# Fewer dots in one loop and more in the next, and one-hot rows in four operations instead of two

## Chip, cores and metric

The kernel runs on one core of a Trainium2 chip. The metric is device microseconds of one execution. Three runs of the kernel before took 3621.79, 3626.04 and 3632.48 us; the median is 3626.04.

## The reference, cut to what matters

One inference step of a one-layer trunk: a mixer, then a product-key retrieval over 128 x 128 single-neuron experts (PEER), then an input embedding. The change lies in the retrieval:

```
def one(xb):
    q = (xb @ w_q).reshape(blk, PEER_HEADS, 2, PEER_DHALF)
    s = jnp.einsum('thpc,hpnc->thpn', q, keys32)
    sv, si = lax.top_k(s, PEER_TOPK)
    ...
    cs, ci = lax.top_k(cand, PEER_TOPK)
    eidx = jnp.take_along_axis(cidx, ci, axis=-1)
    g = jax.nn.softmax(cs, axis=-1)
    u = U[eidx]
    act = jax.nn.gelu(jnp.einsum('thkd,td->thk', u, xb))
    wgt = (g * act)
    return jnp.einsum('thk,thkd->td', wgt, V[eidx])
```

There are 1152 tokens (nine tiles of 128), 8 heads and 16 picks per head, so 128 picks per token out of 16,384 experts with rows of 1024 numbers.

## The kernel before, in words

The tokens are treated in two ways. For the first three tiles (`GT` = 3) the picked rows of `peer_u` are gathered, one row per partition: 3 x 128 = 384 gathers of 128 rows (`PICKS`), each followed by one dot product with the token's own row on VectorE. For the other six tiles (`ND` = 6, 768 tokens) all 16,384 expert activations are computed densely on TensorE, and a weight matrix that is zero but for the picks is multiplied in later. The routine `experts` does both at once:

- TensorE computes 128 blocks of 128 experts (32 quads of four). For each block (`product`), two halves of 24 matmuls with 384 columns. `load` on SyncE brings a block's `peer_u` rows, VectorE transposes them (`turn`, L1410), ScalarE copies them into a high part (`hi`, L1342), VectorE subtracts to get the low part (`lo`, L1415). TensorE needs the low part to begin a block; high and low parts have two buffers.
- GpSimd gathers rows into a ring of six slots (`RING` = 6); it issues gather m once dot m - 6 is done. `dot` on VectorE (L1542) consumes them in order.

The dense blocks pass through three stages with dots in them, and tables at the top say how many. In the **picks stage** (loop over `ND` = 6, two quads each, `dense_picks`) VectorE also ranks candidates for a tile (`next_sums`, `subkey`, `softmax`, `best_sums`), TensorE transposes the result at the iteration's end (L1669), ScalarE copies it into `picks`, and VectorE adds the remainder (`rest_of_g`, L1523). `DOTS_STEP` gives the dots of each of its eight blocks; they stand between `turn` and `lo`. In the **weights stage** (loop over `Q_W` = 12, one quad each) each iteration makes the weight matrix of 2 x 32 tokens in eight batches of 8 tokens: `one_hots` writes for each token the one-hot column of the first sub-key, that of the second, and the latter times the high and the low part of the weight; TensorE multiplies the pairs (`weights`), ScalarE copies the sums out, and SyncE stores them (`store_weights`, L1301, both stores of an iteration behind its quad's other transfers). `DOTS_BATCH` gives the dots behind each of the four batches of 32 tokens. In the **last stage** (four quads) the dots that are left are spread at `DOTS_REST` per block.

Each engine runs its own instructions in the order of the program; semaphores (`scaled`, `w_summed`, `lo_done`, ...) join them.

Of the kernel before, what the change touches and what calls it, by code (L numbers as in the profile page):

```python
# [22 lines left out]
F16 = mybir.dt.float16  # L23
U32 = mybir.dt.uint32
I32 = mybir.dt.int32
ALU = mybir.AluOpType
# [15 lines left out]
NK = 128  # L42
# [1063 lines left out]
SUB = 32  # L1106
NSUB = TD // SUB
QUAD = 4
PAIR = 2
BATCH = 2 * QUAD  # L1110
NB = SUB // BATCH
# [62 lines left out]


RING = 6
DOTS_SUB = 6
DOTS_BATCH = (2, 1, 2, 1)
DOTS_STEP = (3, 3, 3, 3, 3, 3, 3, 3)
NARROW = 4  # L1180
CANDS = NARROW * K + (K - NARROW) * NARROW

# [1 line left out]
def experts(P, xhi, xlo, plain, ga, sv, si_of, region, act_dram, w_dram, after):  # L1184
# [6 lines left out]
    nc = P.nc  # L1191
    u_v = P.a["peer_u"][0].rearrange("(e x j) d -> x e j d", e=4, j=NK)
    with ExitStack() as ctx:
        def sb(n, shape, d=F32):
            return ctx.enter_context(nc.sbuf_tensor(f"ea_{n}", shape, d))
        s = lambda n: ctx.enter_context(nc.semaphore(f"ea_{n}"))
# [13 lines left out]
        iota = sb("iota", [128, NK, PAIR], F16)  # L1210
# [4 lines left out]
        sub = region[:, 6656:7168].bitcast(F16).rearrange("p (n x) -> p n x", x=K * QUAD)  # L1215
        si = si_of(region)
        picks = sb("picks", [128, 4, TD], F16)
        cur = sb("cur", [128, 2, NB, 4, BATCH], F16)
        acc = sb("acc", [128, max(2 * DOTS_SUB, sum(DOTS_STEP))])
        wt = region[:, 0:2 * NK * SUB].rearrange("p (u j t) -> p u j t", u=2, t=SUB)  # L1220
        hot = sb("hot", [128, 2, 4, BATCH // PAIR, NK, PAIR], F16)
        ring = [P.h[:, GT + r] for r in range(RING)]
        pa = ctx.enter_context(nc.psum_tensor("ea_pa", [128, 2, ND_N, 512], F32))
        pr = ctx.enter_context(nc.psum_tensor("ea_pr", [128, 4, 128], F32))
        pw = ctx.enter_context(nc.psum_tensor("ea_pw", [128, 2, QUAD, NK], F32))
# [4 lines left out]
        u_t, hi_done, lo_done, summed, gelued = map(s, ("u_t", "hi", "lo", "summed", "gelued"))  # L1230
        made, self_ok, shifted, exped, rows_ready, rows_t, picks_hi, picks_done = map(
            s, ("made", "self", "shifted", "exped", "rows", "rows_t", "picks_hi", "picks_done"))
        cur_ready, onehot, scaled, w_summed, w_ready = map(
            s, ("cur", "onehot", "scaled", "w_summed", "w"))
        Q_DENSE = 2
        W0 = GT + ND * Q_DENSE
        Q_W = NSUB // 2
# [1 line left out]
        Q_REST = TAIL - W0 - Q_W  # L1239
        PER_A, PER_W = sum(DOTS_STEP), 2 * DOTS_SUB  # L1240
        DOTS_A, DOTS_W = ND * PER_A, NSUB * DOTS_SUB
        DOTS_REST = (PICKS - DOTS_A - DOTS_W) // (4 * Q_REST)
        assert DOTS_A + DOTS_W + DOTS_REST * 4 * Q_REST == PICKS and sum(DOTS_BATCH) == DOTS_SUB
        assert PER_A % RING == 0 and PER_W % RING == 0 and len(DOTS_STEP) == 4 * Q_DENSE

        def at_block(q, r):

            return q + r // 4, r % 4
# [4 lines left out]

        def over_n(x):

            return x.rearrange("p x (q a t) -> p x q a t", a=1, t=PAIR).broadcast_to([128, 2, BATCH // PAIR, NK, PAIR])

        with nc.Block() as block:
            @block.gpsimd
# [141 lines left out]
            def _(e):  # L1401
                v_ = nc.vector
# [10 lines left out]
                def lo(q, r):  # L1413
                    e.wait_ge(hi_done, q * 4 + r + 1)
                    nc.vector.tensor_tensor(chunks(ulo[:, r % 2]), ut[:], chunks(uhi[:, r % 2]).bitcast(F32),  # L1415
                                            ALU.subtract).then_inc(lo_done, 1)
# [110 lines left out]
                def one_hots(i, v, c):  # L1527

                    b = (i * 2 + v) * NB + c
                    e.wait_ge(w_summed, b * 2 + 2)  # L1530
                    e.wait_ge(scaled, b + 1)
                    one, spots, parts = hot[:, c % 2], over_n(cur[:, v, c, 0:2]), over_n(cur[:, v, c, 2:4])
                    numbers = iota[:].rearrange("p (x q n) t -> p x q n t", x=1, q=1).broadcast_to(list(spots.shape))
                    v_.tensor_tensor(one[:, 0:2], numbers, spots, ALU.is_equal).then_inc(onehot, 1)
                    e.wait_ge(onehot, b + 1)
                    v_.tensor_tensor(one[:, 2:4], one[:, 1:2].broadcast_to(list(parts.shape)), parts,
                                     ALU.mult).then_inc(scaled, 1)

                def dot(m, r, before, dst):

# [5 lines left out]
                split(0, 1)  # L1546
                e.wait_ge(made, 3)
                v_.sem_inc(picks_done, 1)
                v_.sem_inc(scaled, 2)

                def dots(n, per, first, start, counts):

                    m = start
                    for _ in range(counts):
                        dot(m, m % RING, n * (per // RING) + (first + m) // RING, acc[:, m:m + 1])
                        m += 1
                    return m

                def keep_dots(n, per, first):
                    e.wait_ge(ga.dotted, n * per + (first + per))  # L1560
                    v_.tensor_copy(ga.dots[:, bass.ds(n * per + first, per)], acc[:, 0:per]).then_inc(ga.dots_ready, 1)
# [11 lines left out]
                def dense_picks(o, i, more):  # L1573
# [8 lines left out]
                    for r in range(4 * Q_DENSE):  # L1582
                        turn(*at_block(i * Q_DENSE + GT, r + 2))
                        if r in steps:
                            steps[r]()
                        start = dots(i, PER_A, 0, start, DOTS_STEP[r])
                        lo(*at_block(i * Q_DENSE + GT, r + 2))
# [8 lines left out]
                with e.Fori(0, Q_W) as i:  # L1596
                    m = 0
                    e.wait_ge(ga.dots_ready, i + (ND + 1))
                    for v in range(2):
                        n = i * 2 + v  # L1600
                        v_.tensor_copy(cur[:, v].rearrange("p c x t -> p x c t"),
                                       picks[:, :, bass.ds(n * SUB, SUB)].rearrange("p x (c t) -> p x c t", t=BATCH)
                                       ).then_inc(cur_ready, 1)
                        e.wait_ge(cur_ready, n + 1)
                        for u in range(2):
                            after_next = at_block(i + W0, 2 * v + u + 2)
                            turn(*after_next)
                            for c in range(2 * u, 2 * u + 2):
                                one_hots(i, v, c)
                                m = dots(i, PER_W, DOTS_A, m, DOTS_BATCH[c])  # L1610
                                if c == 2 * u:
                                    lo(*after_next)
                    keep_dots(i, PER_W, DOTS_A)
# [14 lines left out]
            @block.tensor  # L1628
            def _(e):
                nc.tensor.sem_inc(summed, 2 * ND_N)  # L1630
                nc.tensor.sem_inc(w_summed, 4)

                def product(q, r, n):
                    u = r % 2
                    e.wait_ge(lo_done, q * 4 + r + 2)
                    e.wait_ge(gelued, (q * 4 + r) * ND_N + n + 1)
                    cols = slice(n * ND_W, (n + 1) * ND_W)
                    for k in range(KC):
                        last = three_passes(nc, pa[:, u, n, 0:ND_W], (uhi[:, u, k], ulo[:, u, k]),
                                            (xhi[:, k, cols], xlo[:, k, cols]), k == 0, k == KC - 1)  # L1640
                    last.then_inc(summed, 1)

                def weights(n, c):
                    b = n * NB + c
                    e.wait_ge(scaled, b + 3)
                    for q in range(2):
                        e.wait_ge(w_ready, b * 2 + q + 1)
                        for t in range(QUAD):
                            one = lambda x: hot[:, c % 2, x, (q * QUAD + t) // PAIR, :, t % PAIR]
                            nc.tensor.matmul(pw[:, q, t], one(0), one(2), start=True, stop=False)  # L1650
                            last = nc.tensor.matmul(pw[:, q, t], one(0), one(3), start=False, stop=True)
                        last.then_inc(w_summed, 1)

                for n in range(ND_N):
                    product(0, 0, n)

                def quad(q):
                    for r in range(4):
                        for n in range(ND_N):
                            product(*at_block(q, r + 1), n)  # L1660

                with e.Fori(0, GT) as i:
                    quad(i)
                with e.Fori(0, ND) as i:
                    quad(i * Q_DENSE + GT)
                    quad(i * Q_DENSE + (GT + 1))
                    e.wait_ge(rows_ready, i + 1)
                    for n in range(3):
                        last = nc.tensor.transpose(pr[:, n], rows[:, n], P.ident[:])  # L1669
                    last.then_inc(rows_t, 1)  # L1670
                with e.Fori(0, Q_W) as i:
                    for r in range(4):
                        for n in range(ND_N):
                            product(*at_block(i + W0, r + 1), n)
                            weights(i * 2 + r // 2, (r % 2) * ND_N + n)
                with e.Fori(W0 + Q_W, TAIL) as i:
                    quad(i)
                for r in range(1, 4):
                    for n in range(ND_N):
                        product(TAIL, r, n)  # L1680
# [475 lines left out]
```

## Time and profile before

| | |
|---|---|
| median of three runs | 3626.04 us |
| the profiled execution | 3632.48 us |
| its span | 3630.8 us |
| TensorE busy | 3233.1 us, 89% |
| VectorE busy | 2724.1 us, 75% |
| ScalarE busy | 1060.8 us, 29% |
| GpSimd busy | 975.9 us, 27% |
| dense products of `experts` | about 1030 to 2373 us |

The busy share of an engine is a mean over stages that have different limits. To read what sets the time of a stage, one takes a single iteration of its loop, looks at which engine has no holes in its timeline, and at what the others wait for. The page's recorded durations overlap a little on VectorE, so there the distance from start to start is what adds up.

### The profile page before, as it was taken

What the parts mean: (1) busy time and instruction counts of PE and PEld (TensorE: products, weight loads), DVE (VectorE), ACT (ScalarE), POOL (GpSimd) and SP (SyncE); (2) the same over time, 40 slices, a digit from 0 to 9 for tenths busy, and PEclk for the clock granted to TensorE, in tenths of its full rate; (3) what the DMA queues carried; (4) which work ended last, traced back from release to release, by engine and by line L of the source; (5) the groups of instructions that cost most, each with busy time, mean ns of one, the idle gap of its engine ahead of it and who ended that gap; (6) DMA issues with size and microseconds to landing.
All of it is one profiled execution on the core that took longest, in us unless ns stands there. A gap on an engine that the chain in (4) does not pass through costs nothing. (4 is left out here: it accounts for less than half of the span.)

```text
span 3630.8 us, 52472 instructions
## 1 busy us (share of the span) xinstructions
PE 3233.1 (89%) x17880; PEld 2942.6 (81%) x17880; DVE 2724.1 (75%) x4967; ACT 1060.8 (29%) x1419; POOL 975.9 (27%) x796
## 2 busy tenths in 40 slices
PE   6998566979979999899999987779999999999988
PEld 6998344779979988899999987768888888888778
DVE  3000766268889888889999987659999999999853
ACT  3112434121122222225555531122222222222233
POOL 0000000000002444444444446423333333333300
PEclk9999666989989999999999999889999999999989
DMA  3223221011145888889999999889999999999721
GB/s 112 86 86 108 79 76 61 18 28 39 26 125 181 253 263 252 246 252 306 323 326 324 323 332 338 298 292 352 359 352 354 359 353 350 351 357 345 248 76 53
DMA packets 411350, 822.83 MB, mean 227 GB/s; under 512 B 40704, under 2 KB 262800, under 8 KB 403856
## 3 DMA queue, kind: packets, MB, share of 16 engines
q1 hardware_dynamic: 300688, 419.27, 35.4%
q0 software_dynamic: 110592, 402.70, 32.6%
q8 instruction: 35, 0.57, 0.1%
q14 instruction: 35, 0.29, 0.0%
HBM read 696.74 MB, written 125.12 MB: 226 GB/s over the span
## 5 line engine op out<-in xcount | busy, mean ns | idle before, releaser
L232 PE MATMUL ea_pa<-rest_hi,ea_uhi 128*128 128x384 f32 x2048 | 711.5, 347 | 131.5 <-DVE ea_ulo L1415 129.8
L1137 POOL DMA_INDIRECT h<-in_peer_u,ga_rows x384 | 562.6, 1465 | 741.6 <-DVE ea_acc L1542 513.1
L233 PE MATMUL ea_pa<-rest_lo,ea_uhi 128*128 128x384 f32 x2048 | 698.3, 341 | 0.0
L234 PE MATMUL ea_pa<-rest_hi,ea_ulo 128*128 128x384 f32 x2048 | 698.2, 341 | 0.0
L1137 POOL DMA_INDIRECT eo_ring<-in_peer_v,ga_rows x384 | 406.3, 1058 | 695.7 <-DVE h L1826 629.1
L232 PEld LDWEIGHTS ea_pa<-rest_hi,ea_uhi 128*128 128x128 f32 x2048 | 395.5, 193 | 143.8 <-issue 93.1
L1826 DVE SCALAR_TENSOR_TENSOR h<-eo_ring,eo_share,h 128x1024 f32<-128x1024 f32 x384 | 490.9, 1279 | 0.5 <-DMA eo_ring<-in_peer_v,ga_rows 0.5
L1542 DVE CUSTOM_DVE_ANT_0 h<-h,plain 128x1024 f32<-128x1024 f32 x384 | 454.2, 1218 | 42.0 <-DMA h<-in_peer_u,ga_rows 41.9
L233 PEld LDWEIGHTS ea_pa<-rest_lo,ea_uhi 128*128 128x128 f32 x2048 | 395.6, 193 | 0.0
L234 PEld LDWEIGHTS ea_pa<-rest_hi,ea_ulo 128*128 128x128 f32 x2048 | 394.8, 193 | 0.0
L1762 ACT ACTIVATE eo_phi<-eo_prod 128x512 fp32r<-128x512 f32 x192 | 121.6, 633 | 775.7 <-DVE eo_prod L1800 724.2
L232 PE MATMUL eo_held<-eo_vhi,eo_phi 128*128 128x512 f32 x768 | 300.1, 391 | 22.1 <-DVE eo_vlo L1791 21.5
L1348 ACT ACTIVATE ea_stage<-ea_pa 128x384 f32<-128x384 f32 x256 | 126.2, 494 | 652.9 <-PE ea_pa L234 630.0
L233 PE MATMUL eo_held<-eo_vlo,eo_phi 128*128 128x512 f32 x768 | 299.5, 390 | 0.0
L234 PE MATMUL eo_held<-eo_vhi,eo_plo 128*128 128x512 f32 x768 | 299.5, 390 | 0.0
L232 PE MATMUL eo_part<-eo_vhi,eo_phi 128*128 128x512 f32 x768 | 298.9, 389 | 0.1
L233 PE MATMUL eo_part<-eo_vlo,eo_phi 128*128 128x512 f32 x768 | 298.8, 389 | 0.0
L234 PE MATMUL eo_part<-eo_vhi,eo_plo 128*128 128x512 f32 x768 | 298.8, 389 | 0.0
L1356 ACT ACTIVATE region<-ea_pw 128x512 f32<-128x512 f32 x192 | 200.6, 1157 | 56.7 <-DMA w_scratch<-region 48.9
L1791 DVE TENSOR_TENSOR eo_vlo<-region,eo_vhi 128x1024 fp32r<-128x1024 f32 x128 | 156.6, 1224 | 79.5 <-ACT eo_vhi L1757 79.5
L402 DVE TENSOR_TENSOR win_lo<-win_raw,win_hi 128x1024 fp32r<-128x1024 f32 x24 | 29.4, 1226 | 242.0 <-ACT win_hi L375 241.7
L232 PE MATMUL pz<-xhi,win_hi 128*128 128x384 f32 x576 | 193.5, 336 | 5.3 <-DVE win_lo L402 5.3
(317 smaller groups left out, 6203.5 us busy)
## 6 DMA issues: line engine op xcount, KB each, us to landing
ea_raw<-in_peer_u SPq DMA_DIRECT2D x512, 128.0 KB, 5.7
region<-in_peer_v SPq DMA_DIRECT2D x128, 512.0 KB, 10.4
act_scratch<-ea_stage SPq DMA_DIRECT2D x128, 384.0 KB, 4.9
w_scratch<-region SPq DMA_DIRECT2D x24, 2048.0 KB, 12.0
region<-w_scratch SPq DMA_DIRECT2D x16, 1536.0 KB
region<-act_scratch SPq DMA_DIRECT2D x16, 1536.0 KB
eo_wt<-w_scratch SPq DMA_DIRECT2D x16, 1536.0 KB, 13.7
eo_at<-act_scratch SPq DMA_DIRECT2D x16, 1536.0 KB, 18.0
```

Source lines behind the costliest of these rows:

```text
L232: nc.tensor.matmul(out, w[0], x[0], start=first, stop=False)
L233: nc.tensor.matmul(out, w[0], x[1], start=False, stop=False)
L234: return nc.tensor.matmul(out, w[1], x[0], start=False, stop=last)
L402: nc.vector.tensor_tensor(wlo[:, u], raw[:, u], whi[:, u].bitcast(F32), ALU.subtract).then_inc(lo_done, 1)
L1137: nc.gpsimd.indirect_dma_start(out=dst, out_offset=None, in_=table, in_offset=bass.IndirectOffsetOnAxis(ap=self.rows[:, m % GT, m // GT:m ...
L1348: nc.scalar.activation(stage[:, u, n * ND_W:(n + 1) * ND_W], pa[:, u, n, 0:ND_W], ACT.Gelu_apprx_tanh).then_inc(gelued, 1)
L1356: nc.scalar.activation(dst, pw[:, q % 2], ACT.Copy, scale=1.0 / G_SCALE).then_inc(w_ready, 1)
L1542: v_.tensor_tensor_reduce(out=ring[r], in0=ring[r], in1=plain[:, m % GT], scale=1.0, scalar=0.0, op0=ALU.mult, op1=ALU.add, accum_out=dst) ...
L1762: nc.scalar.activation(phi[:, t % 3], prod[:, t % 3], ACT.Copy).then_inc(phi_done, 1)
L1791: v.tensor_tensor(vlo[:, u, jj], raw[:, jj % 2], vhi[:, u, jj].bitcast(F32), ALU.subtract).then_inc(vlo_done, 1)
L1826: v.scalar_tensor_tensor(out=h_t, in0=ring[:, m % RING], scalar=share[:, m:m + 1], in1=h_t, op0=ALU.mult, op1=ALU.add).then_inc(gathered, 1)
```

## The change

The tables move dots: `DOTS_STEP` from 24 per iteration of the picks stage to 12, `DOTS_BATCH` from 6 per 32 tokens to 9 (an iteration of the weights stage has 64 tokens). The count for the last stage follows from the rest, 384 - 72 - 216 = 96, and is as before. `cur` is laid out by kind and then by token, `hot` by kind and then by buffer; `one_hots` issues four operations of 1024 elements instead of two of 2048, and signals two semaphores (`scaled_hi`, `scaled_lo`) where it signalled one.

```diff
-DOTS_SUB = 6
-DOTS_BATCH = (2, 1, 2, 1)
-DOTS_STEP = (3, 3, 3, 3, 3, 3, 3, 3)
+DOTS_SUB = 9
+DOTS_BATCH = (2, 2, 3, 2)
+DOTS_STEP = (2, 1, 2, 1, 2, 1, 2, 1)
...
-        cur = sb("cur", [128, 2, NB, 4, BATCH], F16)
-        acc = sb("acc", [128, max(2 * DOTS_SUB, sum(DOTS_STEP))])
+        cur = sb("cur", [128, 2, 4, SUB], F16)
+        acc = sb("acc", [128, 2 * DOTS_SUB])
...
-        hot = sb("hot", [128, 2, 4, BATCH // PAIR, NK, PAIR], F16)
+        hot = sb("hot", [128, 4, 2, BATCH // PAIR, NK, PAIR], F16)
...
-            return x.rearrange("p x (q a t) -> p x q a t", a=1, t=PAIR).broadcast_to([128, 2, BATCH // PAIR, NK, PAIR])
+            return x.rearrange("p (q a t) -> p q a t", a=1, t=PAIR).broadcast_to([128, BATCH // PAIR, NK, PAIR])
+
+        def over_q(x):
+
+            return x.rearrange("p (q n) t -> p q n t", q=1).broadcast_to([128, BATCH // PAIR, NK, PAIR])
...
-                    e.wait_ge(scaled, b + 1)
-                    one, spots, parts = hot[:, c % 2], over_n(cur[:, v, c, 0:2]), over_n(cur[:, v, c, 2:4])
-                    numbers = iota[:].rearrange("p (x q n) t -> p x q n t", x=1, q=1).broadcast_to(list(spots.shape))
-                    v_.tensor_tensor(one[:, 0:2], numbers, spots, ALU.is_equal).then_inc(onehot, 1)
-                    e.wait_ge(onehot, b + 1)
-                    v_.tensor_tensor(one[:, 2:4], one[:, 1:2].broadcast_to(list(parts.shape)), parts,
-                                     ALU.mult).then_inc(scaled, 1)
+                    e.wait_ge(scaled_lo, b + 1)
+                    i_, j_, gh, gl = (over_n(cur[:, v, x, c * BATCH:(c + 1) * BATCH]) for x in range(4))
+                    v_.tensor_tensor(hot[:, 3, c % 2], over_q(iota[:]), j_, ALU.is_equal).then_inc(onehot_j, 1)
+                    v_.tensor_tensor(hot[:, 0, c % 2], over_q(iota[:]), i_, ALU.is_equal)
+                    e.wait_ge(onehot_j, b + 1)
+                    v_.tensor_tensor(hot[:, 1, c % 2], hot[:, 3, c % 2], gh, ALU.mult).then_inc(scaled_hi, 1)
+                    v_.tensor_tensor(hot[:, 2, c % 2], hot[:, 3, c % 2], gl, ALU.mult).then_inc(scaled_lo, 1)
...
-                        v_.tensor_copy(cur[:, v].rearrange("p c x t -> p x c t"),
-                                       picks[:, :, bass.ds(n * SUB, SUB)].rearrange("p x (c t) -> p x c t", t=BATCH)
-                                       ).then_inc(cur_ready, 1)
+                        v_.tensor_copy(cur[:, v], picks[:, :, bass.ds(n * SUB, SUB)]).then_inc(cur_ready, 1)
...
-                    e.wait_ge(scaled, b + 3)
+                    e.wait_ge(scaled_hi, b + 1)
+                    e.wait_ge(scaled_lo, b + 3)
...
-                            one = lambda x: hot[:, c % 2, x, (q * QUAD + t) // PAIR, :, t % PAIR]
-                            nc.tensor.matmul(pw[:, q, t], one(0), one(2), start=True, stop=False)
-                            last = nc.tensor.matmul(pw[:, q, t], one(0), one(3), start=False, stop=True)
+                            one = lambda x: hot[:, x, c % 2, (q * QUAD + t) // PAIR, :, t % PAIR]
+                            nc.tensor.matmul(pw[:, q, t], one(0), one(1), start=True, stop=False)
+                            last = nc.tensor.matmul(pw[:, q, t], one(0), one(2), start=False, stop=True)
```

VectorE in the weights stage, from the second batch's one-hots to the next block's transpose, before. `ISA` with `h,ea_acc` is a dot and the `ISA` with `ea_acc` behind it stores its sum.

```order
L1534 TENSOR_TENSOR ea_hot<-ea_iota,ea_cur 128x2048
L1536 TENSOR_TENSOR ea_hot<-ea_hot,ea_cur 128x2048
L1542 ISA h,ea_acc<-h,plain 128x1024
L1542 ISA ea_acc 128x1
L1409 REGISTER_ALU
L1410 STREAM_TRANSPOSE ea_ut<-ea_raw 128x1024
```

The same place of the changed kernel, whose lines are numbered 4 higher:

```order
L1537 TENSOR_TENSOR ea_hot<-ea_iota,ea_cur 128x1024
L1538 TENSOR_TENSOR ea_hot<-ea_iota,ea_cur 128x1024
L1540 TENSOR_TENSOR ea_hot<-ea_hot,ea_cur 128x1024
L1541 TENSOR_TENSOR ea_hot<-ea_hot,ea_cur 128x1024
L1546 ISA h,ea_acc<-h,plain 128x1024
L1546 ISA ea_acc 128x1
L1546 ISA h,ea_acc<-h,plain 128x1024
L1546 ISA ea_acc 128x1
L1413 REGISTER_ALU
L1414 STREAM_TRANSPOSE ea_ut<-ea_raw 128x1024
```

One dot more stands ahead of the transpose, and each one-hot operation is half as wide.

VectorE at the end of an iteration of the picks stage, before: from `rest_of_g` to the subtraction that the next block needs.

```order
L1523 SCALAR_TENSOR_TENSOR ea_picks<-ea_pr,ea_picks 128x128
L1542 ISA h,ea_acc<-h,plain 128x1024
L1542 ISA ea_acc 128x1
L1542 ISA h,ea_acc<-h,plain 128x1024
L1542 ISA ea_acc 128x1
L1542 ISA h,ea_acc<-h,plain 128x1024
L1542 ISA ea_acc 128x1
L1415 TENSOR_TENSOR ea_ulo<-ea_ut,ea_uhi 128x4x8x32
```

And now:

```order
L1527 ISA
L1527 REGISTER_ALU
L1527 SCALAR_TENSOR_TENSOR ea_picks<-ea_pr,ea_picks 128x128
L1546 ISA h,ea_acc<-h,plain 128x1024
L1546 ISA ea_acc 128x1
L1419 TENSOR_TENSOR ea_ulo<-ea_ut,ea_uhi 128x4x8x32
```

Two dots have left the place between the two.

## Rows read from the trace of the kernel before

**Rows 1.** The page: span, and busy time of each engine.

```profile
span 3630.8 us, 52472 instructions
...
PE 3233.1 (89%) x17880; PEld 2942.6 (81%) x17880; DVE 2724.1 (75%) x4967; ACT 1060.8 (29%) x1419; POOL 975.9 (27%) x796
```

**Rows 2.** Busy time by stretch: picks iteration, low clock, weights stage, last stage.

```profile
core 0: us, PE busy (x) PEld busy (x) DVE busy (x) ACT busy (x) POOL busy (x), PEclk, DMA share, GB/s
1461.80:1540.20 78.40, 70.31 (x387) 69.10 (x387) 67.81 (x157) 19.35 (x30) 36.79 (x25) 0.96 0.84 254
1540.40:1543.00 2.60, 2.58 (x8) 2.59 (x9) 2.60 (x9) 1.06 (x1) 1.61 (x2) 0.50 0.78 244
1704.30:1747.90 43.60, 42.04 (x321) 40.00 (x321) 42.33 (x51) 24.15 (x29) 18.36 (x12) 1.00 0.99 324
2140.00:2160.00 20.00, 11.57 (x63) 11.26 (x61) 12.09 (x20) 5.01 (x6) 9.38 (x8) 0.83 1.00 369
2160.00:2280.00 120.00, 92.24 (x473) 89.09 (x471) 92.28 (x137) 19.39 (x29) 77.31 (x60) 0.93 1.04 340
```

**Rows 3.** Timeline of VectorE, a weights iteration (start, us, engine, line, operation, names).

```profile
1704.33 0.17 DVE L1561 COPY ga_dots<-ea_acc 128x12 f32 x1
...
1722.73 1.22 DVE L1534 TENSOR_TENSOR ea_hot<-ea_iota,ea_cur 128x2048 f16<-128x2048 f16 x1
1723.99 1.22 DVE L1536 TENSOR_TENSOR ea_hot<-ea_hot,ea_cur 128x2048 f16<-128x2048 f16 x1
1725.13 1.22 DVE L1542 CUSTOM_DVE_ANT_0 h<-h,plain 128x1024 f32<-128x1024 f32 x1
...
1726.27 0.19 DVE L1601 COPY ea_cur<-ea_picks 128x128 f16 x1
1726.72 1.25 DVE L1410 STREAM_TRANSPOSE ea_ut<-ea_raw 128x1024 f32<-128x1024 f32 x1 [0.25 <-DVE ea_cur L1601]
...
1747.93 0.17 DVE L1561 COPY ga_dots<-ea_acc 128x12 f32 x1
```

**Rows 4.** VectorE's fp16 group of 1024 elements (columns as section 5 of the page).

```profile
L1496 DVE TENSOR_TENSOR region<-region 128x1024 f16<-128x1024 f16 x12 | 8.3, 692 | 0.4
```

**Rows 5.** Waits of one weights iteration (us in total, times, longest).

```profile
POOL h L1137 <- DVE ea_acc L1542: 24.0, 8, 4.9
```

**Rows 6.** Timeline of VectorE, picks stage: `next_sums`, and the iteration's end.

```profile
1463.39 1.47 DVE L1460 MAX8 ea_best<-region 128x8 f32<-128x112 f32 x8
...
1468.65 1.22 DVE L1542 CUSTOM_DVE_ANT_0 h<-h,plain 128x1024 f32<-128x1024 f32 x1
...
1535.41 0.29 DVE L1523 SCALAR_TENSOR_TENSOR ea_picks<-ea_pr,ea_picks 128x128 f32 x1 [8.92 <-ACT ea_picks L1381]
...
1539.05 1.22 DVE L1415 TENSOR_TENSOR ea_ulo<-ea_ut,ea_uhi 128x1024 fp32r<-128x1024 f32 x1
```

**Rows 7.** Timeline of TensorE in the picks stage.

```profile
1499.39 0.43 PE L232 MATMUL ea_pa<-rest_hi,ea_uhi 128*128 128x384 f32 x1 [0.71 <-DVE ea_ulo L1415]
...
1540.42 0.68 PE L232 MATMUL ea_pa<-rest_hi,ea_uhi 128*128 128x384 f32 x1 [6.15 <-DVE ea_ulo L1415]
...
1545.62 0.34 PE L233 MATMUL ea_pa<-rest_lo,ea_uhi 128*128 128x384 f32 x1
1545.80 0.33 PE L234 MATMUL ea_pa<-rest_hi,ea_ulo 128*128 128x384 f32 x1
```

**Rows 8.** Timeline of VectorE, last stage.

```profile
2154.59 1.23 DVE L1542 CUSTOM_DVE_ANT_0 h<-h,plain 128x1024 f32<-128x1024 f32 x1 [7.02 <-DMA h<-in_peer_u,ga_rows]
```

**Rows 9.** DMA issues, from section 6 of the page.

```profile
ea_raw<-in_peer_u SPq DMA_DIRECT2D x512, 128.0 KB, 5.7
...
act_scratch<-ea_stage SPq DMA_DIRECT2D x128, 384.0 KB, 4.9
w_scratch<-region SPq DMA_DIRECT2D x24, 2048.0 KB, 12.0
```

**Rows 10.** SyncE's timeline at one weights iteration's end.

```profile
2140.57 1.92 SPq L1301 DMA_DIRECT2D w_scratch<-region  x2
```

More of the change, by code:

```diff
@@ L1232, in experts @@
             s, ("made", "self", "shifted", "exped", "rows", "rows_t", "picks_hi", "picks_done"))
-        cur_ready, onehot, scaled, w_summed, w_ready = map(
-            s, ("cur", "onehot", "scaled", "w_summed", "w"))
+        cur_ready, onehot_j, scaled_hi, scaled_lo, w_summed, w_ready = map(
+            s, ("cur", "onehot_j", "scaled_hi", "scaled_lo", "w_summed", "w"))
         Q_DENSE = 2
@@ L1548, in _ @@
                 v_.sem_inc(picks_done, 1)
-                v_.sem_inc(scaled, 2)
+                v_.sem_inc(scaled_lo, 2)
                 def dots(n, per, first, start, counts):
```

## The prediction

> **What bounds the kernel now.** I read the page's busy times first: TensorE 89% of the span, VectorE 75% [rows 1]. No share decides here, because the edits touch one routine (`experts`) whose two stages have different limits, so the busy times by stretch come next, one iteration at a time. An iteration of the picks stage (six of them, two quads of blocks each) takes 78.4 us with TensorE busy 70.3; one of the weights stage (twelve, one quad each) takes 43.6 us with VectorE busy 42.3 and TensorE 42.0 [rows 2]. Both engines are nearly full in the second, so the reader must ask which of them has slack.
>
> The timeline of VectorE answers that. From one `ga_dots` copy to the next is 43.60 us [rows 3]. Instructions stand end to start: a one-hot batch (L1534, L1536) takes 1722.73 to 1725.13, that is 2.40, and a dot 1.14 from start to start (1725.13 to 1726.27), although its record says 1.22: 0.08 of overlap. A transpose, recorded at 1.25, is then 1.17, a subtraction of 1.22 is 1.14 [rows 3, 6]. Adding up an iteration: 4 transposes at 1.17, 4 subtractions at 1.14, 8 batches at 2.40, 12 dots at 1.14 and two `cur` copies at 0.45 (1726.27 to 1726.72) give 43.0, which leaves 0.6 for the `ga_dots` copy and its waits. So VectorE has no hole there. The waits agree: GpSimd waits 24.0 us in that iteration for dots to free ring slots [rows 5], so gathers are ahead of the dots. **In the weights stage VectorE sets the pace, with TensorE 1.6 us behind it.**
>
> The picks stage is another case. VectorE stands 8.92 us idle once per iteration, at L1523, where it wants what TensorE's three transposes at the end of the iteration deliver. It then runs three dots and only after them the subtraction (L1415) that the next product needs [rows 6], and TensorE stands 6.15 us meanwhile [rows 7]. After that gap TensorE's granted clock is 0.50, the 1.2 GHz level [rows 2], eight matmuls fill 2.58 us there, 0.32 each, where at full clock they start 0.18 apart, and the stretch lasts to 1545.6, some 15 or 16 matmuls [rows 2, 7]: 15 x 0.15 = 2.2 us. Two more waits of 0.7 per iteration, of which one stands in [rows 7], are for late subtractions. Everything else there is TensorE's own work.
>
> **The change part by part.** *Moving the dots.* Picks iterations go from 24 dots to 12 and weights iterations from 12 to 18; 6 x 12 = 72 dots leave the one and 12 x 6 = 72 enter the other. The last stage keeps 6 per block. VectorE's total is unchanged; what counts is where a dot lies on the path.
>
> In the weights stage every dot is on the path: 6 x 1.14 = 6.9 us per iteration. TensorE's 42.0 us then lie under some 51, so it does not matter.
>
> In the picks stage most of the 12 dots taken away stood beside matmuls and bring nothing. What comes off the path: two of the three dots between L1523 and the subtraction (2 x 1.14 = 2.3 us), and the two waits of 0.7, since the blocks in question lose a dot or two. The remainder of the 6.15 (transposes, ScalarE's three copies, one dot, the subtraction: 3.9) stays. So 3.7 us for each of six, 22 us; I take 20, since the last iteration has no `best_sums` behind which to be late. Bounds: the 2.3 alone, 14 us, and 4.2 + 2.2 = 6.4 per iteration, 38 us, if all the rest of the idle time (78.4 - 70.3 - 3.9) and the low clock go too. I don't expect that: with full clock the first block takes 8.3, but VectorE needs some 10.4 for its next subtraction (copy and transpose, 5.3 of `next_sums` [rows 6], two dots, the subtraction), so the time gained turns into a wait.
>
> *Splitting the one-hots.* Two operations on 2048 elements become four on 1024. The nearest row is the 1024-element fp16 operation of the same kind, 692 ns [rows 4] against 1.22 us for 2048 [rows 3]. With the overlap of 0.08 that is 0.61 each, 2.44 per batch against 2.40; the wait between a batch's first and second half now has another operation in front of it and vanishes into that figure. Eight batches: +0.3 us per iteration. Bounds: 4 x 0.692 = 2.77 without overlap, +3.0 per iteration, and below, if half-size operations ran at double rate, 4 x 0.35 = 1.40, -8.0 per iteration. The value is the row's.
>
> The Trainium skill speaks against this edit: its page "VectorE: DVE Perf Modes", section "Rules for kernel authors", advises for chained operations to "Minimize op *count*", and section "Two Vector instructions with no wait between them" lets a held operation start only when every earlier one has finished. By that rule in full the split would cost the 2.77. The timeline shows starts 0.08 ahead of the recorded ends, across different lines, so the trace agrees with it only as far as an operation is held; I go by the timeline and keep the other as a rival.
>
> *The new `cur` layout* replaces a permuting copy of 128 elements by a plain one (0.2 us, twice per iteration) and is worth nothing I can see. *The two semaphores instead of one* on TensorE's side: `scaled_hi` is signalled before `scaled_lo` by the same engine in order, so the second wait still decides. It cannot start a matmul earlier.
>
> *What the moved dots ask of the DMAs.* A dot needs a 512 KB gather, issued when the dot six places earlier has ended. Per weights iteration 12 x 512 + 16 x 128 + 4 x 384 + 2 x 2048 KB = 14.2 MB go in 43.6 us, which is the 325 GB/s of the row, at a DMA share of 0.99 [rows 2, 9]. With 18 gathers it is 17.3 MB. In the last stage the DMAs are the limit: VectorE waits there for gathers [rows 8], and they move 340 GB/s at a share of 1.04 [rows 2]. At 340 the 17.3 MB take 50.9 us, the same as VectorE's 43.6 + 6.9 + 0.3 = 50.8. A tie, and the load isn't even: both stores of `w_scratch` (2 MB each, 12.0 us to landing [rows 9]) leave together at the iteration's end [rows 10]. Behind such a pair VectorE once waited 7.02 us, when it took its ring in one run of dots [rows 8]. Adding up the durations above, some 13 to 18 us lie in the new order between the end of a dot and the start of the one six places later, so I expect small waits: 1.4 us per iteration. Bounds: 0, and 4.7 (to 55.5) if a large part of that 7.02 comes back every time.
>
> **Sum.** Weights stage: 6.9 + 0.3 + 1.4 = 8.6, times 12 = +103. Picks stage -20. Last stage, everything before and everything behind: 0. Net +83 on the profiled execution's 3632.5 us (span 3630.8), that is 3715.5. The median of the runs is 3626.0, so the forecast for the median is 3709.
>
> **Rivals.**
> A, the DMAs become the limit of the weights stage: 55.5 us per iteration, +11.9 x 12 - 20 = +123, 3749. For it: share 0.99 already. Against: 369 GB/s were moved in the 20 us behind the last pair of stores [rows 2], so there is some reserve.
> B, operations don't overlap: 53.5 + 1.4 per iteration, 11.3 x 12 - 20 = +116, 3742.
> C, smaller: no waits for gathers (7.2 x 12 = 86) and the picks stage returns its full 38: +48, 3674.
> D, the move is neutral: 82 us of dots leave a stage that VectorE binds and enter one that it binds, 3630. Against: VectorE's 8.92 us of idle time in the picks stage say it isn't bound by work there.
> E, faster: the place is the one-hot batch. If a half-size operation over one contiguous row cost 0.35, a batch would be 1.40, VectorE's iteration 43.6 + 6.9 - 8.0 = 42.5, TensorE would set 43.0, and the total would be -7 - 20 = -27, 3599. It decides from 0.43 us per operation downwards (then the weights iteration grows by only 1.5, which the picks stage pays back). Against it: 692 ns for that size in the trace; for it only that the layout differs from that row's.
>
> **Chances.** Forecast 0.62, A 0.12, B 0.07, C 0.13, D 0.03, E 0.03. Range: from between C and the forecast (3680) to a little over A (3755); D, E and half of C lie below it, and a small tail above. A measurement of this kernel tells 0.3% (11 us) from no change. Faster by more than that: E, 0.03. Within: D, 0.03. Slower: the rest, 0.94.
>
> **What would show it.** Weights iterations of 51 to 53 us between `ga_dots` copies, VectorE without holes but short waits for gathers, TensorE idle 9 to 10 us in each, its clock still 1.00. The 1024-element one-hots at about 0.69 us recorded and 0.61 apart. Picks iterations near 75 us with TensorE's gap near 3.9. The last stage unchanged, at a DMA share of 1.04. I am wrong if the one-hots take half of that, if VectorE waits more than 4 us per weights iteration for gathers, or if the picks stage returns more than 40 us.

## The result, and the profile after

The changed kernel takes 3683.77 us (median of four, 3681.33 to 3689.75) against 3623.91 for the kernel before (four runs): a ratio of 1.0164, 95% interval 1.0142 to 1.0186, or 60 us slower. The forecast was 3709, +83 us, with 3680 to 3755 as its range.

The changed kernel's page; the busy times answer to [rows 1]:

```profile
span 3676.2 us, 52714 instructions
...
PE 3229.0 (88%) x17880; PEld 2939.3 (80%) x17880; DVE 2729.5 (74%) x5159; ACT 1067.2 (29%) x1419; POOL 957.1 (26%) x796
```

The same work takes 45 us more: VectorE is 2729.5 us busy against 2724.1. So the loss isn't in added work, but in where the work lies. Busy time by stretch, one picks iteration, one weights iteration, and the last stage, to be read beside [rows 2]:

```profile
core 0: us, PE busy (x) PEld busy (x) DVE busy (x) ACT busy (x) POOL busy (x), PEclk, DMA share, GB/s
1439.40:1512.30 72.90, 69.03 (x387) 68.43 (x387) 54.34 (x132) 19.12 (x30) 16.64 (x13) 0.97 0.65 187
1737.90:1788.70 50.80, 43.77 (x322) 41.57 (x321) 49.69 (x80) 24.73 (x29) 26.94 (x19) 0.97 0.98 342
2214.00:2334.00 120.00, 96.36 (x495) 93.21 (x494) 98.22 (x146) 21.52 (x31) 81.02 (x62) 0.93 1.04 354
```

A picks iteration went from 78.4 to 72.9 us (others of the changed kernel take up to 73.6), a weights iteration from 43.6 to 50.8. The last stage has its DMA share of 1.04 as before, and VectorE waits there 35.5 us for gathers in the changed kernel where it waited 41.3. The timeline of VectorE in a weights iteration answers to [rows 3] (start, duration, line, operation, names):

```profile
1737.89 0.18 DVE L1565 COPY ga_dots<-ea_acc 128x18 f32 x1
...
1740.14 0.65 DVE L1537 TENSOR_TENSOR ea_hot<-ea_iota,ea_cur 128x1024 f16<-128x1024 f16 x1
1740.71 0.68 DVE L1538 TENSOR_TENSOR ea_hot<-ea_iota,ea_cur 128x1024 f16<-128x1024 f16 x1
1741.31 0.69 DVE L1540 TENSOR_TENSOR ea_hot<-ea_hot,ea_cur 128x1024 f16<-128x1024 f16 x1
1741.91 0.68 DVE L1541 TENSOR_TENSOR ea_hot<-ea_hot,ea_cur 128x1024 f16<-128x1024 f16 x1
1742.52 1.22 DVE L1546 CUSTOM_DVE_ANT_0 h<-h,plain 128x1024 f32<-128x1024 f32 x1
```

The four one-hot operations take 1740.14 to 1742.52, 2.38 us, where the two took 2.40. The twelve intervals between `ga_dots` copies are 50.5 to 50.8 us, with nothing between the instructions but VectorE's short waits for its own copies, which were there before. The waits of this iteration, answering to [rows 5]:

```profile
POOL h L1137 <- DVE ea_acc L1546: 22.6, 9, 4.2
...
PE ea_pw L1653 <- DVE ea_hot L1541: 7.0, 6, 1.8
```

GpSimd is still the one that waits for dots, and no row has a dot that waits for a gather, here or in any of the twelve iterations. TensorE now waits 7.0 us for one-hots. Its granted clock is 0.97 in this iteration and its busy time 43.8; in the next one they are 1.00 and 42.5. The end of a picks iteration, VectorE's timeline and TensorE's (compare [rows 6, 7]):

```profile
1439.64 0.44 PE L232 MATMUL ea_pa<-rest_hi,ea_uhi 128*128 128x384 f32 x1 [3.74 <-DVE ea_ulo L1419]
...
1509.83 0.29 DVE L1527 SCALAR_TENSOR_TENSOR ea_picks<-ea_pr,ea_picks 128x128 f32 x1 [9.90 <-ACT ea_picks L1385]
1510.04 1.22 DVE L1546 CUSTOM_DVE_ANT_0 h<-h,plain 128x1024 f32<-128x1024 f32 x1
...
1511.18 1.22 DVE L1419 TENSOR_TENSOR ea_ulo<-ea_ut,ea_uhi 128x1024 fp32r<-128x1024 f32 x1
```

TensorE's gap is 3.74 instead of 6.15, and it is the only one left in the iteration. In sum: the twelve weights iterations take 609.0 us instead of 523.1, +86. Up to the end of the picks stage the changed kernel's trace is 31 us ahead. Of these, 2.9 lie in front of the dense blocks (ScalarE copies out the first half block at 1034.73 instead of 1037.59; over the runs of this case that moment lies between 1034.7 and 1042.3, so it is scatter), and 28.5 are the picks stage's own. So the two stages give 86 - 28.5 = +57, and the last `ga_dots` copy stands 54.5 later (2194.85 against 2140.37). The span grew by only 45, because the rest took 9 us less in this execution than in that one. From the last `ga_dots` copy to the first use of a gathered row in the output stage the traces of this case take 248.2 to 256.1 us, with no order by kernel, and 256.1 is the kernel before's. The medians, 60 us apart, agree with +57 as far as such scatter lets one tell.

### The profile page after: what moved, and what is told of

It reads as the page before. It is cut to its first block and busy times, and to the rows that moved or that the text cites. A ratio compares the mean times of both kernels' runs of the same rounds, so it can differ in the third digit from the quotient of the medians.

```text
span 3676.2 us, 52714 instructions
## 1 busy us (share of the span) xinstructions
PE 3229.0 (88%) x17880; PEld 2939.3 (80%) x17880; DVE 2729.5 (74%) x5159; ACT 1067.2 (29%) x1419; POOL 957.1 (26%) x796
## 5 line engine op out<-in xcount | busy, mean ns | idle before, releaser
L1137 POOL DMA_INDIRECT h<-in_peer_u,ga_rows x384 | 544.9, 1419 | 811.6 <-DVE ea_acc L1546 590.1
L1546 DVE CUSTOM_DVE_ANT_0 h<-h,plain 128x1024 f32<-128x1024 f32 x384 | 453.7, 1217 | 36.2 <-DMA h<-in_peer_u,ga_rows 35.5
L1419 DVE TENSOR_TENSOR ea_ulo<-ea_ut,ea_uhi 128x1024 fp32r<-128x1024 f32 x128 | 156.3, 1221 | 69.0 <-ACT ea_uhi L1346 68.5
```

The source lines that it names most:

```text
L1137: nc.gpsimd.indirect_dma_start(out=dst, out_offset=None, in_=table, in_offset=bass.IndirectOffsetOnAxis(ap=self.rows[:, m % GT, m // GT:m ...
L1546: v_.tensor_tensor_reduce(out=ring[r], in0=ring[r], in1=plain[:, m % GT], scale=1.0, scalar=0.0, op0=ALU.mult, op1=ALU.add, accum_out=dst) ...
```

## The experiments

**1. The split alone.** The changed kernel with the old tables:

```diff
-DOTS_SUB = 9
-DOTS_BATCH = (2, 2, 3, 2)
-DOTS_STEP = (2, 1, 2, 1, 2, 1, 2, 1)
+DOTS_SUB = 6
+DOTS_BATCH = (2, 1, 2, 1)
+DOTS_STEP = (3, 3, 3, 3, 3, 3, 3, 3)
...
-        acc = sb("acc", [128, 2 * DOTS_SUB])
+        acc = sb("acc", [128, max(2 * DOTS_SUB, sum(DOTS_STEP))])
```

> The new layout and the four one-hot operations alone, with the dots as before (24 per picks iteration, 12 per weights iteration). Theory: the split is worth next to nothing, 0.3 us per weights iteration: iterations of 43.6 to 43.9 us, the total 0 to +4 us. Rival: the split costs what four recorded durations cost, 2.7 per batch instead of 2.4, +2 to +3 us per iteration, +24 to +36 us, and the moved dots account for only 25 to 35 us of the 60. Second rival: the split frees VectorE or TensorE and is a gain of over 5 us that the moved dots hide.

Ratio 1.0007 (0.9997 to 1.0016), 3629.2 us beside 3626.5. Weights iterations are 43.7 us. VectorE's timeline:

```profile
1758.92 0.68 DVE L1537 TENSOR_TENSOR ea_hot<-ea_iota,ea_cur 128x1024 f16<-128x1024 f16 x1
1759.52 0.69 DVE L1538 TENSOR_TENSOR ea_hot<-ea_iota,ea_cur 128x1024 f16<-128x1024 f16 x1
1760.13 0.68 DVE L1540 TENSOR_TENSOR ea_hot<-ea_hot,ea_cur 128x1024 f16<-128x1024 f16 x1
1760.73 0.68 DVE L1541 TENSOR_TENSOR ea_hot<-ea_hot,ea_cur 128x1024 f16<-128x1024 f16 x1
1761.33 1.22 DVE L1546 CUSTOM_DVE_ANT_0 h<-h,plain 128x1024 f32<-128x1024 f32 x1
```

Recorded at 0.68, 0.60 from start to start: 0.08 of overlap at this width as at the wider one. Both rivals fall. The split and the layout cost 0.1 us per iteration.

**2. The tables alone**, on the kernel before:

```diff
-DOTS_SUB = 6
-DOTS_BATCH = (2, 1, 2, 1)
-DOTS_STEP = (3, 3, 3, 3, 3, 3, 3, 3)
+DOTS_SUB = 9
+DOTS_BATCH = (2, 2, 3, 2)
+DOTS_STEP = (2, 1, 2, 1, 2, 1, 2, 1)
```

> The tables of the change on the kernel before, one-hots and layout as they were. Theory: all of the change is here: weights iterations of 43.6 + 6 x 1.14 = 50.5 us, picks iterations of 73.2, +83 - 31 = +52, with what the profile's last stage scatters 50 to 60 us above the kernel before. Rival (the split costs): only +25 to +35 us. Rival (the DMAs wait in the weights stage and the split happened to space the dots): iterations over 51.5 us, more than +65.

Ratio 1.0164 (1.0146 to 1.0181), 3687.0 us: the whole change. Two `ga_dots` copies in a row:

```profile
1742.97 0.18 DVE L1561 COPY ga_dots<-ea_acc 128x18 f32 x1
...
1793.57 0.18 DVE L1561 COPY ga_dots<-ea_acc 128x18 f32 x1
```

50.60 us, that is 43.60 + 7.0 for six dots: 6.84 by their 1.14, and 0.1 of a longer wait at the first `cur` copy. Picks iterations are 72.9 to 73.6, as in the changed kernel.

**3. Fewer dots in the tail only.** The same 24 per picks iteration:

```diff
-DOTS_STEP = (3, 3, 3, 3, 3, 3, 3, 3)
+DOTS_STEP = (3, 4, 3, 3, 4, 3, 3, 1)
```

> 24 dots per picks iteration as before, but one instead of three behind the wait for the picks (steps 3,4,3,3,4,3,3,1). Theory: what the picks stage gave back is VectorE's chain at the iteration's end: two dots, 2.3 us, off TensorE's gap (6.15 to 3.85), and up to 0.9 from the shorter low clock, so 75.3 to 76.2 us per iteration and -14 to -19 us in all. Rival: the picks stage gained because VectorE had fewer dots in the whole iteration; then moving two dots within it returns next to nothing, over 77.5 per iteration, within 5 us of before. The gap between -14 to -19 and the 31 of the changed kernel is then what the other ten dots bring.

Ratio 1.0018 (1.0006 to 1.0029), and picks iterations of 78.3 to 78.9 us (the last, which has no `best_sums`, 75.9 where it was 77.0): no gain, as the rival said. My theory fell here, and the trace says why. TensorE's timeline at one iteration's start, and the waits of the next iteration:

```profile
1383.84 0.68 PE L232 MATMUL ea_pa<-rest_hi,ea_uhi 128*128 128x384 f32 x1 [3.74 <-DVE ea_ulo L1415]
...
PE ea_pa L232 <- DVE ea_ulo L1415: 9.0, 4, 3.7
...
DVE ea_picks L1523 <- ACT ea_picks L1381: 8.8, 1, 8.8
```

The gap at the end did shrink to 3.74, exactly as computed, but the two dots that left the tail came back as later subtractions: TensorE waits four times, 9.0 us in all, and VectorE's own wait is the 8.8 that it was. In the kernel before, VectorE's 8.92 us of idle time in [rows 6] aren't slack. The timeline of all engines ahead of that wait, in the kernel before:

```profile
1523.99 1.22 DVE L1415 TENSOR_TENSOR ea_ulo<-ea_ut,ea_uhi 128x1024 fp32r<-128x1024 f32 x1
...
1525.34 0.44 PE L232 MATMUL ea_pa<-rest_hi,ea_uhi 128*128 128x384 f32 x1 [0.70 <-DVE ea_ulo L1415]
...
1533.78 0.49 PE L1669 MATMUL ea_pr<-ident,ea_rows 128*128 128x128 f32 x3
...
1534.40 0.61 ACT L1381 ACTIVATE ea_picks<-ea_pr 128x128 f32 x3
```

VectorE runs without a hole from L1523 of one iteration to the subtraction of the next one's seventh block, at 1523.99. TensorE has waited for it and then needs a block (1525.34 to 1533.78, 8.4 us) and the transposes, and ScalarE its copies, before L1523 can go on at 1535.41. VectorE's list and that block are one closed loop of 78.4 us, and every dot in the list costs 1.14, wherever it stands. That is a reading of one trace so far; runs 5 and 6 test it.

**4. The move the other way.**

```diff
-DOTS_SUB = 6
-DOTS_BATCH = (2, 1, 2, 1)
-DOTS_STEP = (3, 3, 3, 3, 3, 3, 3, 3)
+DOTS_SUB = 3
+DOTS_BATCH = (1, 0, 1, 1)
+DOTS_STEP = (4, 5, 4, 5, 4, 5, 4, 5)
```

> The move the other way: 36 dots per picks iteration (steps 4,5,4,5,4,5,4,5), 6 per weights iteration (batches 1,0,1,1), 6 per block in the last stage. Theory: VectorE paces the weights stage with TensorE 1.6 us behind, so removing 6.9 us of dots returns only until TensorE binds: 42.0 to 42.8 us per iteration, -10 to -19 in all. In the picks stage 12 more dots are 13.7 us of VectorE's time on 69.5 that it works now plus 8.9 idle: it binds, 85 to 89 us per iteration, +40 to +65. Total +25 to +50. Rival (the stages trade dot for dot, VectorE's total decides): within 10 us of before. Rival (VectorE alone sets the weights stage): 36.7 us per iteration, -83 there, and the total 15 to 45 us faster than before.

Ratio 1.0242 (1.0225 to 1.0258), 3713.7 us, +87 where +25 to +50 was expected. The weights stage gave back 25 us (10 to 19 expected), so the miss is all the picks stage's. Busy time by stretch, a picks and a weights iteration:

```profile
1443.60:1542.90 99.30, 74.28 (x387) 72.12 (x387) 81.80 (x179) 19.78 (x30) 55.38 (x37) 0.90 0.84 264
1784.50:1826.00 41.50, 41.23 (x321) 39.94 (x320) 35.74 (x40) 23.69 (x29) 6.37 (x6) 1.00 0.83 263
```

The weights iteration stops at 41.5 us with TensorE busy 41.2: TensorE is the next bound, 2.1 us below, so at the kernel before's tables the two are all but balanced there. The picks iteration grew by 20.9 us, to 99.3 instead of 85 to 89. 12 dots in a closed loop are 13.7, where the expectation had counted the idle time as room for them. The rest is in the waits of that iteration:

```profile
DVE ea_picks L1523 <- ACT ea_picks L1381: 10.2, 1, 10.2
...
DVE h L1542 <- DMA h<-in_peer_u,ga_rows: 5.6, 3, 2.6
```

5.6 us for gathers that had not landed, and 1.3 more at L1523. 13.7 + 5.6 + 1.3 = 20.6. The 1.3 are TensorE's: it had stood 5.90 us before the loop's block instead of 0.70, and its granted clock was 0.50 in the block's first 2 us (1524.40 to 1526.40), where it was 1.00 in the kernel before.

**5. L1523 moved behind the subtraction**, still 24 dots, three in each block. The loop theory made a prediction of its own:

```diff
-                    steps[7] = lambda: rest_of_g(i)
...
                         lo(*at_block(i * Q_DENSE + GT, r + 2))
+                    rest_of_g(i)
                     keep_dots(i, PER_A, 0)
```

> The kernel before with rest_of_g moved from ahead of the last block's dots to behind its subtraction, so that three dots and the subtraction (3 x 1.14 + 1.14 = 4.6 us) lie in the 8.9 us in which VectorE waited. New theory, from the run with fewer dots in the tail: in the picks stage VectorE's whole list up to the subtraction of the iteration's seventh block, then one block of TensorE (8.4) and its transposes, make one closed loop, so any dot in it costs 1.14 wherever it stands, and one in the wait costs nothing. Then 78.4 - 4.6 = 73.8 us per picks iteration, six of them: -24 to -28 us, 3599 to 3603. Old theory (only the gap of 6.15 and the short waits lie on the path; the other dots are hidden): the gap goes whole but a wait of about 4.7 behind it comes, 72 us or below, -38 us. Rival (TensorE's end sets the picks stage and the order on VectorE matters not): within 5 us of before.

Ratio 0.9944 (0.9927 to 0.9961), 3605.8 us beside 3627.1. Picks iterations of 74.7 to 75.0 us: 3.5 off where the loop theory said 4.6 and the old theory 6.4 or more. VectorE's wait at L1523 fell from 8.92 to 4.27, the 4.6 of the theory; what is missing stands in small new waits, 0.6 for the `ga_dots` copy instead of 0.3 and 0.8 at a subtraction that waits for ScalarE's high part. TensorE's gap at the end is gone and one of 4.95 stands a block later. The order of VectorE's list matters, though the number of dots in it is the same: what lies in the wait is free.

**6. The same with six dots in the wait and none behind it.**

```diff
-DOTS_STEP = (3, 3, 3, 3, 3, 3, 3, 3)
+DOTS_STEP = (0, 3, 3, 3, 3, 3, 3, 6)
```

> As the run before in this list, with the dots of a picks iteration at 0,3,3,3,3,3,3,6, still 24. New theory: six dots and the subtraction lie in the wait, 8.0 us off the loop: 70.4 us per picks iteration by VectorE; by TensorE 8 x 8.32 + 0.8 for the transposes + about 1.6 of waiting for the first subtraction = 69.0. So 70 to 71.5, -42 to -50 us, 3577 to 3585. Rival (six dots in a row empty the ring and VectorE waits for gathers, 2 to 6 us per iteration): 73 to 76, -15 to -32.

Ratio 0.9886 (0.9864 to 0.9907), 3585.2 us, 42 us faster than the kernel before and the best of the case. Picks iterations are 71.3 to 72.3 us, at the upper edge of what the loop theory said. Busy time of a picks iteration, and VectorE's timeline at its end:

```profile
1437.60:1509.20 71.60, 69.00 (x387) 68.42 (x387) 67.70 (x156) 19.11 (x30) 35.91 (x24) 0.98 0.90 278
...
1503.62 1.22 DVE L1542 CUSTOM_DVE_ANT_0 h<-h,plain 128x1024 f32<-128x1024 f32 x1
1507.08 1.22 DVE L1542 CUSTOM_DVE_ANT_0 h<-h,plain 128x1024 f32<-128x1024 f32 x1 [2.23 <-DMA h<-in_peer_u,ga_rows]
1508.23 1.22 DVE L1415 TENSOR_TENSOR ea_ulo<-ea_ut,ea_uhi 128x1024 fp32r<-128x1024 f32 x1
1509.37 0.28 DVE L1523 SCALAR_TENSOR_TENSOR ea_picks<-ea_pr,ea_picks 128x128 f32 x1
```

L1523 doesn't wait any more. VectorE has one hole here, 2.23 us for a gather in the run of dots that empties the ring; both the theory and its rival are in that row. 71.6 us with 69.0 of TensorE: the two engines now run side by side.

**7. The changed kernel with three dots in the tail.** Twelve dots per picks iteration:

```diff
-DOTS_STEP = (2, 1, 2, 1, 2, 1, 2, 1)
+DOTS_STEP = (1, 1, 2, 1, 1, 2, 1, 3)
```

> The changed kernel with its 12 dots per picks iteration at 1,1,2,1,1,2,1,3: three in the tail instead of one. With 12 dots TensorE should bind the stage (no gap but the one of 3.7), so here the tail is on the path: new theory 73.2 + 2.3 = 75.5 us per picks iteration, +14 us on the changed kernel, up to +20 with the low clock, 3698 to 3704. Rival (a tail costs nothing in either kernel, since only the total of VectorE's dots counts): 73.2, 3684.

Against the kernel before 1.0180 (1.0163 to 1.0197), 3691.1 us where the changed kernel had 3683.8 and the same tables on the kernel before 3687.0. The median, up 4 to 7 us, is less than the +14 expected and can hardly be told from nothing. The traces tell more: the iterations are 74.9 to 75.7 us where they were 72.9 to 73.6, TensorE's gap is 6.03 again, and the last `ga_dots` copy stands at 2205.29 instead of 2194.85, 10.4 us later. That is less than six times 2.3, since some iterations grew by less (73.6 to 75.3, 73.5 to 74.9). With twelve dots TensorE binds the stage and the tail is on the path; with 24 (run 3) it isn't a special place at all.

**8. The changed kernel with its dots bunched.**

```diff
-DOTS_BATCH = (2, 2, 3, 2)
+DOTS_BATCH = (0, 0, 9, 0)
```

> The changed kernel with the nine dots of every 32 tokens in one run (batches 0,0,9,0). Dots, bytes and everything else are equal. The changed kernel showed no wait for a gather in the weights stage although the DMAs move 342 GB/s there. Theory: the spacing of the dots covers the latency of 5 to 12 us; nine in a run empty the ring of six after 6.9 us, and the three behind wait 2 to 8 us in all per run: +4 to +16 us per iteration, +50 to +190 in total. Rival (the DMAs have slack and the latency is short): under +1 us per iteration, total within 12 us of the changed kernel.

Ratio 1.0404 (1.0384 to 1.0425), 3775.0 us, 91 above the changed kernel. Weights iterations are 56.3 to 61.0 us. VectorE's wait for gathers in a stretch of 61 us:

```profile
DVE h L1546 <- DMA h<-in_peer_u,ga_rows: 9.3, 5, 2.3
```

Over the whole stage these waits are 51, 91.0 us in all and 3.4 at most, which is the whole loss. So the gathers' latency is there, and in the changed kernel the spacing of the dots covers it entirely.

## Why the prediction was right, and where its terms missed

**The weights stage, right in mechanism.** VectorE had no hole, each dot cost 1.14 us, and 6 x 12 of them made the kernel slower. Runs 1 and 2 put all of the loss on the tables and run 4 confirms that TensorE stands just below. Measured 7.17 per iteration. TensorE's idle time was to be 9 to 10 us at a clock of 1.00; it was 7.0 at 0.97 in the iteration shown and 8.2 at 1.00 in the next.

**The waits for gathers, mis-sized.** I put 1.4 us per iteration there, 17 in all; measured none. The tie that I computed (17.3 MB at 340 GB/s, 50.9 us) was real as an amount, since the iteration moved 342 GB/s at a share of 0.98, but a tie in amounts is no wait as long as the ring of six covers the latency. I had the 13 to 18 us between a dot and its slot's next use, and 12.0 for the slowest stores; by those two numbers alone nothing should have been added. The 7.02 of [rows 8] came from six dots in a run. Run 8 shows that runs of dots bring such waits, though none that long, and the changed kernel's weights stage has no run of more than three.

**The split, right:** +0.3 forecast, 0.1 to 0.2 measured. The Trainium skill's page "VectorE: DVE Perf Modes", section "Rules for kernel authors", advises to keep the number of chained operations small. Run 1 shows next to nothing for two more operations that carry the same elements: 0.1 us per iteration of eight batches, each operation starting 0.08 ahead of the recorded end of the one before.

**The picks stage, the step that failed.** I took 20 us, 3.7 per iteration; measured 28.5 over the stage, 5.5 from the iteration of [rows 2] to its counterpart. The wrong step is "most of the 12 dots taken away stood beside matmuls and bring nothing. What comes off the path: two of the three dots between L1523 and the subtraction". Run 3 moved just those two out of that place and gained nothing. In the kernel before all the dots in VectorE's list lay on a closed loop, 13.7 us for the twelve; but when they go, TensorE binds after some 5 us: its 69.0 us of work and the 3.74 us gap are 72.8 of the 72.9. The row that spoke against me was one I had read: VectorE's 8.92 us idle at L1523, from which I argued under rival D that the stage "isn't bound by work there". An idle stretch with a single cause at a single place can mean that the engine waits for the end of a chain that it began itself. What tells is the rest of its timeline: in the kernel before VectorE had no other hole in the loop, so its list set the time; in the changed kernel it waits 9.90 at the same place but also 7.0 us ahead of its subtractions (L1419), and there TensorE sets it. That my number had the right sign and came within 9 us was luck: TensorE, the second bound, stood at nearly the place where my list of gaps ended.

**The sum.** +103 - 20 was forecast; 86 - 28.5 = 57 is what the two traces show, and 60 the medians. The misses, 17 and 9 us, have the same sign, and so the result lies at the very low end of the range, 3680 to 3755, and nearer to rival C (3674, no waits for gathers) than to the forecast.

## What to carry to other kernels

Before moving work from a loop with an idle engine to a loop without one, ask for each loop what one iteration's closed chain is: follow it from the wait back to where it began, through every engine. An engine that is idle once per iteration at one wait may still be the one that sets the loop, and then its instructions cost their full time everywhere but inside that wait. The cheap repair is often not to remove work but to place it in the wait: here moving one small operation behind the dots, and the dots into the wait, gave 42 us, while taking half the dots out of the loop gave 28.5 and cost 86 elsewhere.

## What the runs showed of the hardware

Moving 342 GB/s with the DMA share at 0.98, the weights stage of the changed kernel had no wait for a gather; with the same bytes per iteration but nine dots in a run there were 9.3 us in one iteration, at 297 GB/s and a share of 0.86. So neither the rate nor the share tells whether transfers hold an engine up; the row of its waits does. TensorE's granted clock fell to 0.50 in the picks stage after gaps of 3.74 us as it did after 6.15. In the changed kernel it stayed low for 3 to 4 us in some iterations (those of 72.9 us, mean 0.97) and for 5 to 6 in the others (those of 73.4 to 73.6, mean 0.96), where in the kernel before it was some 5 every time.
